# Branch and output projections of the second block from high and low parts

### What does this kernel compute?

```python
for l in range(2):
    ...
    y_rg = rg_lru(...) * gelu(a_y)
    y_ml = rms_norm_per_head(o * mlstm(...)) * ml_norm_g[l]
    y_xa = memory_attention(...)
    gates = sigmoid(gate_pre + b_merge[l]).reshape(B, S, 3, D)
    merged = (gates[:, :, 0] * (y_rg @ w_br_rg[l])
              + gates[:, :, 1] * (y_ml @ w_br_ml[l])
              + gates[:, :, 2] * (y_xa @ w_br_xa[l]))
    x = x + merged @ w_out[l]
    h2 = rms_norm(x, norm_ffn_g[l])
    x = x + (swiglu(h2, ...) if l == 0 else moe_swiglu(h2, ...))
return rms_norm(x, final_norm_g)
```

### What was edited?

All 16 units of `brx`, `brr`, `brm` and `wo` of both layers become split units: their weights take the path of ScalarE and GpSimd, and each is three fp32r products for each tile. The activations are split too: `yx` by VectorE as the attention's results are read, `ml_y` and `rg_r` each by a ScalarE copy and a VectorE subtraction over 128 x 2048, `merged` by VectorE in the last read-out. `brm` now comes ahead of `brr`. The gate's product and the sum are made in the PSUM bank. The read-outs of `brx` stand between the pieces of the norm of `ml_y`, whose reciprocal is done in two. `wo` waits for the banks of `brr` in two steps, half a unit each. ScalarE loads the square root's table ahead of the last norm's sums, and the result is stored in four pieces. Page 8 moves into the part of SBUF that is lent to the experts, and the load of `mem2` for layer 1 and the first loads of expert weights wait for other events.

```diff
-    return is_split(name) or name == "kv1"
+    return is_split(name) or name == "kv1" or name[:2] in ("br", "wo")
...
             ("wq", 0, 1), ("ay", 1, 1), ("wk", 0, 1), ("ay", 2, 1), ("wa", 0, 1), ("ay", 3, 1), ("mo", 0, 4),
-            ("brx", 0, 1), ("wx", 0, 1), ("brx", 1, 3), ("gr", 0, 4), ("gm", 0, 4), ("brr", 0, 4), ("brm", 0, 4),
+            ("brx", 0, 1), ("wx", 0, 1), ("brx", 1, 3), ("gr", 0, 4), ("gm", 0, 4), ("brm", 0, 4), ("brr", 0, 4),
             ("wo", 0, 4)]
...
-        kept = sb("kept", [PARTS, 7, KT * (TOK + 3)])
-        with nc.sbuf_tensor("lent", [PARTS, 5, KT * (TOK + 3)], F32) as lent:
+        kept = sb("kept", [PARTS, 6, KT * (TOK + 3)])
+        with nc.sbuf_tensor("lent", [PARTS, 2 * RING, KT * (TOK + 3)], F32) as lent:
             pass
-        expert_parts = sb("expert_parts", [PARTS, 2 * RING - 1, KT * (TOK + 3)], F32R)
-        kept_pages, lent_pages = (0, 1, 2, 3, 6, 7, 8), (4, 5, 9, 10, 11)
+        expert_parts = sb("expert_parts", [PARTS, 2 * RING, KT * (TOK + 3)], F32R)
+        kept_pages, lent_pages = (0, 1, 2, 3, 6, 7), (4, 5, 9, 10, 11, 8)
         page_of = {i: kept[:, kept_pages.index(i), :] for i in kept_pages}
...
+        def tiles(hi, lo):
+
+            return [[a[:, k, :] for k in range(KT)] for a in (hi, lo)]
+
         mem2_hi, mem2_lo = part(9), part(10)
+        yx_hi = [a[:, :, :].rearrange("p i (j t) -> p (i j) t", j=2) for a in (hid_hi, hid_lo)]
+        yx_parts = ([yx_hi[k // 4][:, k % 4, :] for k in range(KT)], tiles(part(8), part(8))[0])
+        ml_parts, rg_parts, merged_parts = tiles(part(4), part(11)), tiles(part(5), part(9)), tiles(part(4), part(10))
         xk, xv, xq, gx = page(5), tokens(6, D), page(8), page(10)
-        yx, merged = xq, gx
+        merged = gx
         ax, ay, gr = padded(9, KT, 3), page(7), page(3)
...
-            sp.wait_ge(merged_ready, 2)
+            p = SLOT[AT["brr1"][3]]
+            sp.wait_ge(bank_read[p % 3], p // 3 + 1)
             for s in (3, 4):
...
             for s in range(RING):
-                sp.wait_ge(unit_done, EU0 + s - RING + 1)
+                sp.wait_ge(lo_ready, 2 * (RANK[EU0 + s - RING] + 1))
                 expert_in(s, 0)
...
-            sp.wait_ge(final_ready, 1)
-            sp.dma_start(out, H).then_inc(stored, 16)
-            sp.wait_ge(stored, 16)
+            for j in range(4):
+                sp.wait_ge(final_ready, j + 1)
+                sp.dma_start(out[:, 2 * j:2 * j + 2, :], H[:, 2 * j:2 * j + 2, :]).then_inc(stored, 16)
+            sp.wait_ge(stored, 4 * 16)
...
-            def parted(b, u, x_hi, x_lo, token_major):
+            def parted(b, u, x_hi, x_lo, token_major, ready=None):
...
                     w_hi, w_lo = half(u, s)
+                    if ready:
+                        ready(s)
                     for m in range(2):
...
-                project(yx, U["brx"][0:1])
+                project(None, U["brx"][0:1], parts=yx_parts)
                 pe.wait_ge(so_ready, n + HEADS - 1)
...
                 norm_round(0, 2)
-                project(yx, U["brx"][1:2])
+                project(None, U["brx"][1:2], parts=yx_parts)
                 norm_round(2, 2)
-                ml_normed = t.add("norm", 1)
-                project(yx, U["brx"][2:4])
+                t.add("norm", 1)
+                project(None, U["brx"][2:4], parts=yx_parts)
                 project(H, U["gr"])
...
-                pe.wait_ge(y_ready, t.add("y", 1))
-                project(rg_r, U["brr"])
-                pe.wait_ge(normed, ml_normed)
-                project(ml_y, U["brm"])
-
-                pe.wait_ge(merged_ready, l + 1)
+                pe.wait_ge(ml_split, l + 1)
+                project(None, U["brm"], parts=ml_parts)
+                pe.wait_ge(rg_split, l + 1)
+                project(None, U["brr"], parts=rg_parts)
+
+                def merged_in(s):
+                    for j in (2 * s, 2 * s + 1):
+                        p = SLOT[U["brr"][j]]
+                        pe.wait_ge(bank_read[p % 3], p // 3 + 1)
+
                 if l == 0:
-                    project(merged, U["wo"])
+                    project(None, U["wo"], parts=merged_parts, ready=merged_in)
                     ffn(AT["ffn2"][0], D_FF2 // 256, lambda: norm(KT, KT, ones))
...
-            project(merged, U["wo"][0:2])
+            project(None, U["wo"][0:2], parts=merged_parts, ready=merged_in)
             for j in range(2):
                 router(j)
-                project(merged, U["wo"][j + 2:j + 3])
+                project(None, U["wo"][j + 2:j + 3], parts=merged_parts)
             router(2)
...
                     squares(src, nk)
+                if root_ahead is not None:
+                    nc.scalar.activation(root_ahead, C("eps"), ACT.Sqrt)
                 roots(nk, gs, dim)
...
-            def opening_by_units(g, u0):
+            def opening_by_units(g, u0, units=None):
                 for j in range(4):
-                    if j == 3:
+                    if units:
+                        done(units[j])
+                    elif j == 3:
                         feed(2 * RANK[u0], u0 - 1 + RING)
...
                 done(U["brx"][0])
-                if l == 0:
-                    act.dma_start(mem2, mem2_in).then_inc(mem_loaded, 16)
                 act.wait_ge(ml_ready, l + 1)
...
                     done(U["brx"][j])
+                act.wait_ge(normed, t.now("norm"))
+                nc.scalar.activation(part(4), ml_y[:, :, :], ACT.Copy).then_inc(ml_high, 1)
                 for j in range(4):
...
                     read_out(U["gm"], j, gml, ACT.Sigmoid, lambda i: P("b_merge", (l * 3 + 1) * KT + i))
+                act.wait_ge(rg_made, l + 1)
+                nc.scalar.activation(part(5), rg_r[:, :, :], ACT.Copy).then_inc(rg_high, 1)
+                for j in range(4):
+                    done(U["brm"][j])
                 for j in range(4):
                     done(U["brr"][j])
-                for j in range(4):
-                    done(U["brm"][j])
                 t.add("x", 1)
                 if l == 0:
-                    opening_by_units(gain("norm_ffn_g", 0), AT["ffn2"][0])
+                    opening_by_units(gain("norm_ffn_g", 0), AT["ffn2"][0], U["wo"])
+                    act.dma_start(mem2, mem2_in).then_inc(mem_loaded, 16)
                     ffn_x(AT["ffn2"][0], D_FF2 // 256, lambda: mem2_squares(1), mem_root)
             for j in range(4):
+                done(U["wo"][j])
                 act.wait_ge(x_ready, 4 * t.now("x") - 4 + j + 1)
...
                     act.wait_ge(expert_full[u % BODY - RING], loads)
-                act.wait_ge(unit_done, EXPERT_UNITS * n + 12 * c + (EU0 + u - RING + 1))
+                if type(n) is int and u < RING:
+                    act.wait_ge(unit_done, EU0)
+                else:
+                    act.wait_ge(unit_done, EXPERT_UNITS * n + 12 * c + (EU0 + u - RING + 1))
                 for s in range(2):
...
                 def put(h):
-                    return v.tensor_copy(yx[:, 2 * h:2 * h + 2, :], two(bank[7]))
+                    hi = yx_hi[h // 2][:, 2 * (h % 2):2 * (h % 2) + 2, :]
+                    did(v.tensor_copy(hi, two(bank[7])))
+                    return v.tensor_tensor(part(8)[:, 2 * h:2 * h + 2, :], two(bank[7]), hi.bitcast(F32), ALU.subtract)
...
-                def gated(name, gate):
+                def gated(name, gate, split=False):
                     for j in range(4):
-                        p = SLOT[U[name][j]]
+                        pair, p = slice(2 * j, 2 * j + 2), SLOT[U[name][j]]
+                        got = two(bank[p % 3])
                         dve.wait_ge(unit_done, U[name][j] + 1)
-                        v.tensor_tensor(at_s[:, :], two(bank[p % 3]).rearrange("p m t -> p (m t)"),
-                                        gate[:, 2 * j:2 * j + 2, :].rearrange("p m t -> p (m t)"), ALU.mult)\
-                         .then_inc(bank_read[p % 3], 1)
-                        wait_read(dve, p)
-                        did(v.tensor_tensor(merged[:, 2 * j:2 * j + 2, :], merged[:, 2 * j:2 * j + 2, :],
-                                            at_s[:, :].rearrange("p (m t) -> p m t", m=2), ALU.add))
+                        did(v.tensor_tensor(got, got, gate[:, pair, :], ALU.mult))
+                        if split:
+                            did(v.tensor_tensor(got, got, merged[:, pair, :], ALU.add))
+                            did(v.tensor_copy(part(4)[:, pair, :], got))
+                            v.tensor_tensor(part(10)[:, pair, :], got, part(4)[:, pair, :].bitcast(F32), ALU.subtract)\
+                             .then_inc(bank_read[p % 3], 1)
+                        else:
+                            v.tensor_tensor(merged[:, pair, :], got, merged[:, pair, :], ALU.add).then_inc(bank_read[p % 3], 1)
+                            wait_read(dve, p)
+
+                def ml_root(i):
+                    dve.wait_ge(rs_ready, t.add("rs", 1))
```

(64 more changed lines are left out.)

### Where does the old version spend its time?

One profiled execution on the slowest core, in us unless ns is written; L12 is line 12 of the kernel. 1 busy time (PEld: TensorE's weight loads), 2 busy tenths in 40 slices (PEclk: granted clock), 3 DMA queues, 4 the chain that ended last, 5 costly groups with the idle time before them and its releaser, 6 DMA issues.

```text
span 3298.0 us, 52184 instructions
## 1 busy us (share of the span) xinstructions
PE 3211.2 (97%) x20270; PEld 2909.6 (88%) x20270; DVE 1995.8 (61%) x2048; ACT 1649.6 (50%) x1960; POOL 1289.5 (39%) x523
## 2 busy tenths in 40 slices
PE   8999999999899999999999999999999999999998
PEld 8998999998699989898999999887888888888886
DVE  6544634645434374261643561627898998998997
ACT  4343434433233344531444455405777777777775
POOL 6864687881058664251888753310000000000000
PEclk9999999999999999999999999999999999999999
DMA  6443554553245443344454433346988998998985
GB/s 235 172 156 125 172 186 153 181 186 131 77 165 180 155 152 141 115 155 152 177 179 179 167 129 151 123 146 247 370 343 333 370 346 336 369 340 338 371 337 199
DMA packets 96793, 704.23 MB, mean 214 GB/s; under 512 B 10880, under 2 KB 10880, under 8 KB 11040
## 3 DMA queue, kind: packets, MB, share of 16 engines
q1 hardware_dynamic: 96336, 700.26, 57.5%
q10 hardware_dynamic: 288, 2.10, 0.2%
q0 software_dynamic: 48, 0.13, 0.0%
HBM read 701.40 MB, written 1.05 MB: 213 GB/s over the span
## 4 chain that ended last, share of the span: by engine, by line
PE 85%; DVE 6%; issue 3%; POOL 3%; ACT 2%; DMA 0%; DVEq 0%; POOLq 0%; ACTq 0%; SPq 0%
PE bank L625 22%; PE bank L626 22%; PE bank L627 22%; PE bank L748 8%; POOL half_lo L587 3%; DVE kept L2381 2%; PE bank L1094 2%; PE bank L745 1%; PE bank L1234 1%; PE bank L713 1%; PE bank L1280 1%; PE bank L1252 1%; PE bank L1135 1%; PE bank L898 1%; DVE rs L1902 0%
## 5 line engine op out<-in xcount | busy, mean ns | idle before, releaser
L587 POOL TENSOR_TENSOR half_lo<-ring,half_hi 128x1024 fp32r<-128x1024 f32 x518 | 1288.6, 2494 | 867.5 <-ACT half_hi L1364 864.0
L1364 ACT ACTIVATE half_hi<-ring 128x1024 fp32r<-128x1024 f32 x518 | 544.9, 1058 | 755.1 <-PE bank L627 664.9
L625 PE MATMUL bank<-h_hi,half_hi 128*128 128x256 f32 x2928 | 838.8, 286 | 16.1 <-POOL half_lo L587 8.4
L627 PE MATMUL bank<-h_hi,half_lo 128*128 128x256 f32 x2928 | 830.6, 284 | 0.0
L626 PE MATMUL bank<-h_lo,half_hi 128*128 128x256 f32 x2928 | 830.5, 284 | 0.0
L625 PEld LDWEIGHTS bank<-h_hi,half_hi 128*128 128x128 f32 x2928 | 562.9, 192 | 23.4 <-issue 6.6
L626 PEld LDWEIGHTS bank<-h_lo,half_hi 128*128 128x128 f32 x2928 | 563.2, 192 | 0.7
L627 PEld LDWEIGHTS bank<-h_hi,half_lo 128*128 128x128 f32 x2928 | 562.9, 192 | 0.0
L1806 ACT ACTIVATE expert_parts<-ring 128x1024 fp32r<-128x1024 f32 x336 | 337.1, 1054 | 113.3 <-PE bank L627 113.3
L1806 ACT ACTIVATE expert_parts<-kept 128x1024 fp32r<-128x1024 f32 x336 | 337.1, 1054 | 83.8 <-PE bank L627 82.1
L625 PE MATMUL bank<-expert_parts,h_hi 128*128 128x512 f32 x896 | 359.3, 401 | 3.5 <-DVE expert_parts L2528 2.0
(11 more groups left out here) (378 smaller groups left out, 4951.2 us busy)
## 6 DMA issues: line engine op xcount, KB each, us to landing
ring<-stream SPq DMA_DIRECT2D x327, 1024.0 KB, 4.8
kept<-experts SPq DMA_DIRECT2D x168, 1024.0 KB, 7.0
ring<-experts SPq DMA_DIRECT2D x168, 1024.0 KB, 6.6
lent<-mem ACTq DMA_DIRECT2D x2, 1024.0 KB, 7.1
con<-consts SPq DMA_DIRECT2D x1, 1505.0 KB, 12.0
kept<-x_in SPq DMA_DIRECT2D x1, 1024.0 KB, 4.9
kept<-mem SPq DMA_DIRECT2D x1, 1024.0 KB, 16.2
out<-kept SPq DMA_DIRECT2D x1, 1024.0 KB, 3.9
```

The lines of the kernel that those rows point to most:

```text
L587: nc.gpsimd.tensor_tensor(half_lo[:, h % HALVES, :], ring[:, u % RING, s * HALF:(s + 1) * HALF], half_hi[:, h % HALVES, :].bitcast(F32), A ...
L625: mm(dst, w_hi, x_hi, start=start, stop=False, skip_group_check=shared)
L627: return mm(dst, w_lo, x_hi, start=False, stop=stop, skip_group_check=shared)
L1364: nc.scalar.activation(half_hi[:, h % HALVES, :], ring[:, u % RING, s * HALF:(s + 1) * HALF], ACT.Copy).then_inc(hi_ready, 1)
```

### What were the times without the change?

| quantity | value |
| --- | --- |
| time, median of 3 runs | 3299.6 us (3299.57 to 3299.77) |
| the profiled execution's time | 3299.82 us |
| its span in the profile | 3298.0 us |
| mean granted TensorE clock | 0.991 |
| TensorE (PE) busy | 3211.2 us, 97% |
| VectorE (DVE) busy | 1995.8 us, 61% |
| ScalarE (ACT) busy | 1649.6 us, 50% |
| GpSimd (POOL) busy | 1289.5 us, 39% |
| PE's share of the chain that ended last | 85% |
| float32 projections, `L748` from `lent`, 1088 matmul records | 237.4 us |
| one half's `half_lo` on GpSimd (`L587`), mean of 518 | 2.494 us |
| the store of the result, from issue to landing | 3.9 us |

### What happened to the run time?

Faster: a run takes 1.0% less time than it did.

The changed kernel takes 3263.89 us (median of 4 runs, 3263.38 to 3269.04); the kernel before took 3299.68 us beside it (4 runs, 3299.57 to 3300.53). That is 35.8 us less, a ratio of 0.9895 with a 95% interval of 0.9883 to 0.9907. The span of the profiled execution went from 3298.0 to 3261.6 us, 36.4 us less, at the same mean granted clock of 0.991.

The account below looks back on a forecast made before the run. TensorE was taken as the bound where the change acts. Gains of 36.8 + 6.7 + 2.8 = 46.3 us, less 6 us of new waiting, leave about 40 us: 3259 us, between 3250 and 3271 us.

Parts of the forecast that it names:

- A unit takes 5.76 us instead of 6.91 us, 36.8 us for 32 units.: Projections of both layers on TensorE: each of 32 split units 1.15 us shorter, 36.8 us less.
- The breaks ahead of gr and of wo go, up to 6.7 us.: TensorE's stands of 1.68 us ahead of gr and again ahead of wo go, up to 6.7 us for two layers.
- 3 us of new waiting per layer, 6 us in all, from GpSimd beside VectorE's long operations.: TensorE waits for low parts that GpSimd makes slowly, only three halves held ahead: 3 us per layer, 6 us in all.
- two new subtractions and a `brx` that gives GpSimd no time to run ahead: Reasons given for the new waiting: subtractions over 128 x 2048 lengthen VectorE's stretch, brx gives GpSimd no lead; 3 us per layer.
- The forecast's strongest way to the other side: Low parts at the disturbed rate in all 32 units, 8.70 us instead of 6.91: adds 57 us, near 3347 us; slower 0.02.
- 2.8 us at the end, from a table load out of the chain and a store in pieces.: Kernel's end: table load of 1.28 us leaves the chain, perhaps 1.5 us of the store hide behind the last norm; 2.8 us.
- Nothing from the experts.: Router and experts: the forecast's sum holds no term for them.

### Why was the prediction right, and where it missed?

The main cause of the outcome is that 32 units of projections became three fp32r products in place of float32 matmuls. With the splitting alone undone, and the copies and subtractions that make the parts with it, the kernel took 3289.63 us, 25.7 us more than with it. The forecast, 3259 us for a measured 3263.9 us, was right in this cause and in the direction, and missed how much is lost again.

**A unit takes 5.76 us instead of 6.91 us, 36.8 us for 32 units.** Right in the mechanism, and a little low: VectorE's read-outs of `brm` follow one another at 5.65 us and those of `brr` at 5.71 us.

```profile
2160.72 0.70 DVE L2482 TENSOR_TENSOR bank<-bank,lent 128x512 f32<-128x512 f32 x1 [4.17 <-PE bank L640]
...
2166.37 0.70 DVE L2482 TENSOR_TENSOR bank<-bank,lent 128x512 f32<-128x512 f32 x1 [4.23 <-PE bank L640]
...
2183.37 0.70 DVE L2482 TENSOR_TENSOR bank<-bank,kept 128x512 f32<-128x512 f32 x1 [2.72 <-PE bank L640]
...
2189.08 0.70 DVE L2482 TENSOR_TENSOR bank<-bank,kept 128x512 f32<-128x512 f32 x1 [2.82 <-PE bank L640]
```

At about 5.7 us, taken for the units of `brx` and `wo` too, the term is 32 x 1.21 = 38.7 us. The Trainium skill, page "FP8 and Floating Point Precision", section "TensorE Precision Notes", says that true float32 takes four passes through the array. The trace agrees roughly: a float32 matmul took 6.91 / 16 = 0.43 us, three to four times the 0.12 us at which fp32r products follow one another.

**The breaks ahead of gr and of wo go, up to 6.7 us.** TensorE stood 1.68 us at either place in each layer. These breaks went, but for 0.23 us in the first unit of `wo`, and not by the splitting: with the projections in float32 and the rest of the change kept, both are gone.

**3 us of new waiting per layer, 6 us in all, from GpSimd beside VectorE's long operations.** This is the step that failed: the waiting was sized at less than half. In this part of layer 1 TensorE had stood 4.7 us, of which 3.4 us went as forecast. With the change it stood 7.3 us, each time for a low part from GpSimd: 1.30 us in `brx2`, 3.15, 1.20 and 1.33 us in `gr`, and 0.28 us in `brm`. So 6 us are new, and 1.5 us more were lost at TensorE's lower clock behind the longest (about 16 products 0.21 us apart instead of 0.12): 7.5 us per layer, not 3. Experiments show two causes, and the forecast named only one.

- The cause it did not name is the order on ScalarE. It makes the high parts of the weights, and the change put a wait for VectorE's norm and a copy of 1.92 us ahead of the next of them. ScalarE stood 4.19 us, GpSimd behind it 4.45 us, and TensorE 3.15 us with only three halves held. With that copy moved behind the read-outs of `gr`, and its subtraction behind the scan, the break was 0.50 us and the kernel took 3258.08 us, 5.8 us less (5.3 us in the stretch from `brx2` to `wo` of the two layers). By the trace the 1.30 us in `brx2` come of the same order, as ScalarE stood 4.05 us there for the sums of squares of the norm; no run takes that wait away.
- The cause it named is real. Three products over 128 x 2048 took 4.35 to 4.44 us each, where in the kernel before an operation of that shape took 2.29 us with GpSimd idle, and GpSimd's halves took 4.17 us instead of 2.4 us. With those products left out the two breaks of 1.20 and 1.33 us went, while the one of 3.15 us stayed. But it does not come of what the forecast blamed, two new subtractions and a `brx` that gives GpSimd no time to run ahead: with the splitting undone neither is there, and breaks of 1.18 and 1.34 us stood in `gr` all the same. The kernel before already had one of 1.34 us, so only the 1.20 us are new, and they come with the rest of the change. With both steps at once, the late copy and no products, the kernel took 3254.07 us, 9.8 us less than with the change as it is (12.9 us in the stretch from `brx2` to `wo`; in the profiled execution the work ahead of it ended 2.3 us later).

The Trainium skill, page "SBUF — State Buffer", section "Who interferes with whom", says that a VectorE instruction with two inputs in SBUF contends with a GpSimd instruction that reads SBUF, by an exclusive lock, and that one with at most one SBUF input, outside VectorE's two-port modes, does not. The trace agrees for the products: side by side with them both engines take nearly twice as long, as if they took turns, and GpSimd's halves stay at 2.4 us beside the gating of `brr`, whose product and sum read one side from PSUM. It does not bear out a full turn each for the recurrence scan, which also reads two inputs in SBUF: four of the eleven halves in the first row took the 16.66 us beside the products, and the other seven, beside the scan of the second row, took 35.92 - 16.66 = 19.26 us, 2.75 us each.

```profile
2102.47 35.92 POOL L600 TENSOR_TENSOR half_lo<-ring,half_hi 128x1024 fp32r<-128x1024 f32 x11 [4.45 <-ACT half_hi L1385]
...
2116.93 22.01 DVE L2520 TENSOR_TENSOR_SCAN lent<-kept,lent 128x256 f32<-128x256 f32 x8
```

The forecast's strongest way to the other side, that all low parts come at the disturbed rate, did not come about: a half took 2.51 us on average.

**2.8 us at the end, from a table load out of the chain and a store in pieces.** Right, 3.3 us: the table load left the chain, and from the last write to the end of the span it is 2.5 us instead of 4.3 us.

**Nothing from the experts.** Missed: router and experts are 3.9 us shorter. Moving page 8 alone in the kernel before made eight passes 2.9 us shorter; of the remaining 1.0 us no run shows the cause.

Together: 38.7 + 6.7 + 3.3 + 3.9 us of gain, less 15 us of new waiting in two layers, is 37.6 us; the span lost 36.4 us, and the 1.2 us between are not accounted for. That the forecast's 40.6 us came so near is in part luck: the waiting was 9 us more than it took, and 6.3 us of gain that it left out or sized too low (units, end, experts) made up for most of that.

### What carries over to other kernels?

When work moves from a bound engine to a chain of helpers, read the chain's order as well as its rates: a helper that feeds the bound engine should not stand in line for a result that is needed only 47 us later (the copy ended at 2101.4 us, `brm` began at 2148.6 us). And with few buffers between, one wait of a helper reaches the bound engine for the most part, 3.15 of 4.45 us here. A gain from fewer passes is best sized from units of the new kind already in the trace, and the waits from those on the engines that feed them. A step worth a few microseconds is judged by the stretch that it changes: work ahead of it, the same in all kernels, ended up to 4.9 us later in one execution than in another.

### What was not expected of the hardware?

After a break of 3.15 us TensorE's products stood 0.21 us apart instead of 0.12 for about 16 products, the lower of its clock levels, and the granted clock of that stretch was 0.90; behind breaks of 1.2 to 1.3 us in the same stretch they were 0.12 us apart again within a few products. Behind a break of 3.14 us at the same place, in the kernel without the three products ahead of the scan, about 26 products stood 0.21 us apart, and the granted clock of the stretch was 0.78; why longer stays open. The place of one page in SBUF, with the same kernel otherwise, changed each pass over an expert from 125.94 to 125.57 us.
